# Zero matmuls on TensorE while it waits for the norm at the layer borders

## What was changed

A tile `idle` of zeros is added. At six borders TensorE multiplies it into a result bank that is free: before it waits for the sum of squares (`WARM_SUM`), before it waits for the diagonal (`WARM_ROOT`), and after the broadcast (`WARM_NORM`, not at the final norm). Between kv and ffn2 it does so 26 times (`WARM_KV`). The border ahead of ffn0 is left as it was. Nobody reads the results.

```diff
+WARM_SUM = {"mixA": 10, "ffn1": 17, "kv": 10, "mixB": 10, "ffn3": 17, "final": 13}
+WARM_ROOT, WARM_NORM, WARM_KV = 6, 12, 26
...
+        idle = sb(ctx, "idle", [P, S], BF16)
...
-        def pe_stats(pe, r):
-
+        def pe_keep_busy(n, bank=0):
+            for _ in range(n):
+                nc.tensor.matmul(ps[:, bank, :], idle[:, 0:P], idle[:], start=True, stop=True)
+
+        def pe_stats(pe, r, name=None):
+            bank = {"ffn1": 7, "ffn3": 3}.get(name, 0)
+            if name is not None:
+                if bank == 0:
+                    pe.wait_ge(pair_free, PAIR0["ffn3"] + FT + 5 if name == "final" else PAIR0[name] + 1)
+                pe_keep_busy(WARM_SUM[name], bank)
             pe.wait_ge(sum_done, 9 * (r + 1))
             for t in range(TT):
                 mm = nc.tensor.matmul(stat[:, t:t + 1], tmp[:, 2, t * P:(t + 1) * P], ones[:, 0:1],
                                       start=True, stop=True)
             mm.then_inc(stat_done, 1)
+            if name is not None:
+                pe_keep_busy(WARM_ROOT, bank)
             pe.wait_ge(diag_done, r + 1)
             nc.tensor.matmul(rb, ones[:], diag[:].rearrange("p t n -> p (t n)"),
                              start=True, stop=True).then_inc(rb_done, 1)
+            if name is not None and name != "final":
+                pe_keep_busy(WARM_NORM, bank)
...
+            nc.vector.memset(idle[:], 0.0).then_inc(setup, 1)
...
-            pe_stats(pe, ROUND["mixA"])
+            pe_stats(pe, ROUND["mixA"], "mixA")
             pe_mixer(pe, "mixA")
-            pe_stats(pe, ROUND["ffn1"])
+            pe_stats(pe, ROUND["ffn1"], "ffn1")
             pe_ffn(pe, 1)
-            pe_stats(pe, ROUND["kv"])
+            pe_stats(pe, ROUND["kv"], "kv")
             pe_kv(pe)
+            pe.wait_ge(pair_free, PAIR0["ffn2"] + 1)
+            pe_keep_busy(WARM_KV)
             pe_ffn(pe, 2)
...
```

More of the change, by code:

```diff
@@ L1519, in _ @@
         def _(pe):
-            pe.wait_ge(setup, 2)
+            pe.wait_ge(setup, 3)
             pe.wait_ge(consts_in, 16 * 4)
@@ L1525, in _ @@
             pe_ffn(pe, 0)
-            pe_stats(pe, ROUND["mixA"])
+            pe_stats(pe, ROUND["mixA"], "mixA")
             pe_mixer(pe, "mixA")
-            pe_stats(pe, ROUND["ffn1"])
+            pe_stats(pe, ROUND["ffn1"], "ffn1")
             pe_ffn(pe, 1)
-            pe_stats(pe, ROUND["kv"])
+            pe_stats(pe, ROUND["kv"], "kv")
             pe_kv(pe)
+            pe.wait_ge(pair_free, PAIR0["ffn2"] + 1)
+            pe_keep_busy(WARM_KV)
             pe_ffn(pe, 2)
-            pe_stats(pe, ROUND["mixB"])
+            pe_stats(pe, ROUND["mixB"], "mixB")
             pe_mixer(pe, "mixB")
-            pe_stats(pe, ROUND["ffn3"])
+            pe_stats(pe, ROUND["ffn3"], "ffn3")
             pe_ffn(pe, 3)
-            pe_stats(pe, ROUND["final"])
+            pe_stats(pe, ROUND["final"], "final")
 def class_order():
```

## The computation

```python
for layer in range(DEPTH):                       # DEPTH = 2
    if layer == N_A_LAYERS:                      # = 1: shared K/V for layer 1
        h_kv = modulate(rms_norm(x, kv_norm_g), kv_mod[:, 0], kv_mod[:, 1])
        kv_bands = shared_kv_bands(h_kv, kv_w, cos, sin)
    h = modulate(rms_norm(x, norm_g[layer, 0]), mod[:, 0, 0], mod[:, 0, 1])
    x = x + 0.5 * mod[:, 0, 2][:, None, :] * swiglu(h, w_gate[layer, 0], w_up[layer, 0], w_down[layer, 0])
    h = modulate(rms_norm(x, norm_g[layer, 1]), mod[:, 1, 0], mod[:, 1, 1])
    y = moba_mixer(...) if layer < N_A_LAYERS else dilated_mixer(...)
    x = x + mod[:, 1, 2][:, None, :] * y
    h = modulate(rms_norm(x, norm_g[layer, 2]), mod[:, 2, 0], mod[:, 2, 1])
    x = x + 0.5 * mod[:, 2, 2][:, None, :] * swiglu(h, w_gate[layer, 1], w_up[layer, 1], w_down[layer, 1])
return rms_norm(x, final_g)
```

## Baseline

| what | before |
|---|---|
| time, median of 3 | 2600.2 us (2595.76 to 2600.55) |
| span of the profiled execution | 2599.5 us |
| TensorE matmul busy | 2433.0 us, 94% |
| VectorE busy | 1375.7 us, 53% |
| ScalarE busy | 868.9 us, 33% |
| DMA, mean | 157 GB/s |

### Its profile

The page is one execution under the profiler, slowest core; times in us unless marked ns, Lnnn a source line. Parts: engine busy times, 40 slices in busy tenths (PEclk is TensorE's granted clock), DMA queues, the critical chain, the costliest instruction groups (busy, mean ns, idle before and its releaser), DMA issues. The chain is left out here.

```text
span 2599.5 us, 34555 instructions
## 1 busy us (share of the span) xinstructions
PE 2433.0 (94%) x12230; PEld 2050.8 (79%) x12230; DVE 1375.7 (53%) x2030; ACT 868.9 (33%) x1214; POOL 133.6 (5%) x125
## 2 busy tenths in 40 slices
PE   2999998999889999989999999998899989899998
PEld 1888886888768888879998888886688878788886
DVE  6555445566676554354445555445567666433333
ACT  2333223344443332232223333222344444333321
POOL 2000000211000000001111000000111000000000
PEclk9999998999889999999999999999899989899999
DMA  6555442655435554335555665435677873222232
GB/s 229 178 192 184 138 130 85 198 170 170 151 105 189 185 191 135 113 118 186 187 181 198 192 194 192 130 119 149 188 218 224 220 187 110 81 97 97 97 96 82
DMA packets 134496, 408.54 MB, mean 157 GB/s; under 512 B 16784, under 2 KB 17168, under 8 KB 134288
## 3 DMA queue, kind: packets, MB, share of 16 engines
q1 hardware_dynamic: 121360, 357.16, 45.0%
q0 software_dynamic: 13056, 50.33, 5.2%
HBM read 355.00 MB, written 52.43 MB: 157 GB/s over the span
## 5 line engine op out<-in xcount | busy, mean ns | idle before, releaser
L268 PE MATMUL ps<-h_hi,w_hi 128*128 128x512 f32 x2048 | 821.7, 401 | 41.4 <-DVE h_lo L663 25.1
L263 DVE TENSOR_TENSOR w_lo<-w_raw,w_hi 128x1024 fp32r<-128x1024 f32 (+2 forms) x388 | 471.6, 1216 | 667.1 <-ACT w_hi L259 666.8
L270 PE MATMUL ps<-h_hi,w_lo 128*128 128x512 f32 x2048 | 808.2, 395 | 0.0
L269 PE MATMUL ps<-h_lo,w_hi 128*128 128x512 f32 x2048 | 808.0, 395 | 0.0
L259 ACT CAST w_hi<-w_raw 128x1024 fp32r<-128x1024 f32 (+2 forms) x388 | 395.8, 1020 | 821.0 <-PE ps L270 817.9
L268 PEld LDWEIGHTS ps<-h_hi,w_hi 128*128 128x128 f32 x2048 | 391.7, 191 | 132.5 <-issue 36.2
L270 PEld LDWEIGHTS ps<-h_hi,w_lo 128*128 128x128 f32 x2048 | 390.4, 191 | 84.1
L269 PEld LDWEIGHTS ps<-h_lo,w_hi 128*128 128x128 f32 x2048 | 391.7, 191 | 75.4
L268 PE MATMUL ps<-act_hi,w_hi 128*128 128x512 f32 x704 | 275.5, 391 | 0.0
L270 PE MATMUL ps<-act_hi,w_lo 128*128 128x512 f32 x704 | 274.1, 389 | 0.0
L269 PE MATMUL ps<-act_lo,w_hi 128*128 128x512 f32 x704 | 273.9, 389 | 0.0
(11 more groups left out here) (87 smaller groups left out, 2381.6 us busy)
## 6 DMA issues: line engine op xcount, KB each, us to landing
w_raw<-gate_up SPq DMA_DIRECT2D x176, 512.0 KB, 3.6
ada_raw<-ada SPq DMA_DIRECT2D x160, 512.0 KB, 4.5
w_raw<-down SPq DMA_DIRECT2D x80, 512.0 KB, 3.5
w_raw<-kv_w SPq DMA_DIRECT2D x48, 512.0 KB, 3.6
w_raw<-mixa_w SPq DMA_DIRECT2D x34, 512.0 KB, 3.9
w_raw<-mixb_w SPq DMA_DIRECT2D x34, 512.0 KB, 4.0
kb<-rot_st POOLq DMA_DIRECT2D x12, 1024.0 KB, 5.1
vb<-v_out POOLq DMA_DIRECT2D x12, 1024.0 KB, 4.9
```

Source lines behind the costliest of these rows:

```text
L263: eng.tensor_tensor(w_lo[:, slot, 0:n], w_raw[:, slot, 0:n], w_hi[:, slot, 0:n].bitcast(F32), ALU.subtract).then_inc(w_lo_done[slot], 2)
L268: nc.tensor.matmul(out_ap, l_hi, r_hi, start=start, stop=False, skip_group_check=skip)
L269: nc.tensor.matmul(out_ap, l_hi, r_lo, start=False, stop=False, skip_group_check=skip)
L270: return nc.tensor.matmul(out_ap, l_lo, r_hi, start=False, stop=stop, skip_group_check=skip)
```

## Measured

The edit hardly moved the run time (-0.42%).

| | before | after |
|---|---|---|
| time, median of 5 | 2599.53 us (2595.76 to 2600.55) | 2588.57 us (2587.23 to 2588.79) |
| span of the profiled execution | 2599.5 us | 2586.0 us |
| mean granted clock | 0.970 | 0.984 |
| TensorE matmul busy | 2433.0 us | 2457.5 us |

The ratio is 0.9958, with a 95% interval of 0.9948 to 0.9969. That is 11 us less, with 8 to 13.5 us inside the interval.

The account below looks back on a forecast made before the run. TensorE was taken to bound the kernel. Savings of 6 us (broadcast), 1.2 us (norm sums) and 7 us (first tiles) sum to 14 us, less 2 us for weight splits: 12 us, so 2588 us, range 2580 to 2597.

Parts of the forecast that it names:

- the work in the waits would hold the clock: At the borders, zero passes fill TensorE's waits, twelve taking 2.6 us against 2.54 us, so the clock should stay at 1.00.
- broadcast at six borders: The two-pass broadcast of the inverse norm, 2.03 us before, is halved, saving about 1.0 us at each border, 6 us.
- eight norm sums at mixA, ffn1, ffn3: Sums taking 1.86 us at the fallen clock save about 0.4 us at three borders, 1.2 us; a table load hides part.
- first tiles of ffn1, kv, ffn2, ffn3: Some 9 to 14 passes leave half clock; VectorE's pace holds the gain to 1.3 to 2.1 us a border, 7 us.
- first tiles of the mixers: At both mixers nothing is gained from the first tiles, since VectorE is the slower side anyway.
- given back by kv's weight splits: Weight splits that come due just after kv's first tile take 2 us off the gain.
- One reading behind the sum: A 65 us feed-forward stretch holds 297 passes of 512 columns, 0.22 us each at full clock; zero passes estimated the same.
- The strongest way to be slower: At six borders zeros do not hold the clock and padding delays real work, about 2632 us; slower by over 0.2%: 0.06.
- The second half of the argument: Padding at 0.43 us a pass before real work: 28 passes, 12.0 us against 6.5 us; 5.5 us lost at five borders.

## Looking back

### Why the prediction was right

The change takes 11 us off because the zero passes keep TensorE's granted clock at 1.00 through the layer borders, where it used to fall to 0.50. Forecast were 2588 us; measured were 2588.57 us. A border is the stretch between two stages (mixA, ffn1, kv, ffn2, mixB, ffn3, final norm) in which TensorE waits for the norm: the sums of squares, the broadcast of the inverse norm, and then the first k tiles (128 features each), which VectorE makes one by one.

**The clock is the cause, and this is shown.** The prediction said that the work in the waits would hold the clock. In the kernel after, it stays at 1.00 from the last real work of a stage to the first tiles of the next at all six borders inside the kernel and through the final broadcast; before, its mean over a border was 0.71 to 0.85. With the same zero passes at 32 columns instead of 512, and everything else kept, the clock fell to 0.50 again, the broadcast ahead of kv took 2.03 us instead of 1.13 us, and the kernel took 2599.85 us, the time of the kernel before (2599.15 us beside it). The Trainium skill ("TensorE: Matmul & The Clock Gate", section "What's actually happening") describes the half rate as the default that activity releases; the trace agrees, with 1.00 and 0.50 as the two levels and the fall in the waits.

**The terms of the sum.** What the forecast was added up from, and what the two profiled executions differ by:

| term | forecast | measured |
|---|---|---|
| broadcast at six borders | 6 us | 5.5 us (0.95, 0.95, 0.91, 0.82, 0.95, 0.93) |
| eight norm sums at mixA, ffn1, ffn3 | 1.2 us | 1.3 us |
| first tiles of ffn1, kv, ffn2, ffn3 | 7 us | 7.25 us (1.40, 2.24, 1.40, 2.21) |
| first tiles of the mixers | 0 | 0.1 us |
| given back by kv's weight splits | -2 us | -0.8 us |
| sum at the borders | 12 us | 13.3 us |

The norm sums were quick already at three borders (1.05 us at kv's, mixB's and the final one), since the clock fell only after them. The first tiles were rightly held to VectorE's pace. At ffn1, kv and ffn3 it delivers a k tile every 1.45 us, TensorE needs 2.6 us for its six passes at half clock and 1.4 us at full clock, so beyond 1.45 us a quicker TensorE gains nothing. The forecast gave the two mixers nothing here because VectorE is the slower side, and that held too: at mixA its tiles come 1.85 us apart, and TensorE catches up with them before the last one even when it starts at half clock; at mixB TensorE has three passes per tile, 1.3 us at half clock, against tiles 1.45 us apart. So the mixers gained only in sums and broadcast.

One reading behind the sum was slightly off. The 0.22 us per pass came from a 65 us stretch with 297 matmuls, but 16 of these are short ones of 128 columns; the full passes there start 0.227 us apart. The zero passes start 0.216 us apart, so nothing in the sum depends on it.

**The mis-sized term.** The forecast took 2 us off for weight splits (VectorE has to split each weight unit in two parts before TensorE can use it) that come due just after kv's first tiles. The mechanism is there and its size was 0.8 us. When kv's first pair of result tiles was done, the border had gained 3.1 us (0.9 us in the broadcast, 2.24 us in the tiles); at the next pair only 2.3 us were left. The waits of TensorE in the kernel after, over kv's first tiles, have one row, which the same stretch before does not have:

```profile
PE ps L275 <- DVE w_lo L270: 0.6, 1, 0.6
```

It accounts for 0.6 of the 0.8 us. VectorE's split of that weight unit begins only once the norm's last tile and a reduction are done:

```profile
1136.79 1.22 DVE L645 TENSOR_REDUCE mod_sum<-ps 128x8 f32<-128x1024 f32 x1
...
1138.31 1.23 DVE L270 TENSOR_TENSOR w_lo<-w_raw,w_hi 128x1024 fp32r<-128x1024 f32 x1
...
1139.66 0.38 PE L275 MATMUL ps<-w_hi,h_hi 128*128 128x256 f32 x1 [0.59 <-DVE w_lo L270]
```

**What the sum does not tell.** The borders give 13.3 us, the medians 11.0 us. Both lie in the interval of the ratio (8 to 13.5 us). The attention of mixA took 295.9 us after and 294.2 us before, in one profiled execution each; it took 295.9 us without the passes after the broadcast and 295.8 us with twice as many, but 293.4 us with only those and 294.0 us with passes of 32 columns. The granted clock goes with it. Over this stretch its mean was 0.94 in the three kernels with about 295.9 us, 0.95 in the two with about 294.1 us and 0.96 in the one with 293.4 us; before and after read:

```profile
453.12:747.29 294.17, 262.94 (x1547) 0.95 0.51 160
...
450.21:746.14 295.93, 268.25 (x1563) 0.94 0.50 159
```

The three slower ones are those whose clock stayed at 1.00 through mixA's sums and broadcast. What lowers the clock inside the attention was not isolated, and there is one execution of each, so whether 1.8 us of the gain is regularly lost there stays open. So the forecast lies within 1 us of the median partly by luck: the 1.2 us that it took off too much for the weight splits cover part of the 2.3 us that the borders gained and the median does not show, and it started from 2600.2 us, 0.7 us above the median that the kernel before came to (2599.53 us), which made up for most of the 1.0 us by which 12 us was too much.

**The other side.** The strongest way to be slower was that zeros do not hold the clock and the padding then runs at half clock in front of real work. Here they did hold it. The second half of the argument is real, but smaller than its price: with the passes before the sum and the diagonal left out, so that the clock fell before the remaining twelve, these delayed ffn1's first tile by 1.3 us and not 2.6 us, since the clock rose while they ran, and that kernel took 2594.7 us, still below the kernel before. Too much padding costs too: with 24 passes instead of twelve after each broadcast the kernel took 2595.6 us.

Where the gain comes from among the waits is less even than the sum suggests. Without the twelve passes after the broadcast the kernel took 2589.6 us, only 1.0 us more than with them, though the borders of its profiled execution lost 2.6 us: filling the waits for the sum and the diagonal was enough to hold the clock at ffn1, though not at kv, mixA, mixB and ffn3.

### What to carry to other kernels

Where TensorE waits a few microseconds between two stages that it bounds, look at the granted clock across the wait and at the start-to-start time of the first passes after it; what runs at 0.50 is what filler work can give back, but only as far as the engine that feeds those passes allows. Filler has to give TensorE work and not only instructions: here passes of 512 columns held the clock, and as many passes of 32 columns did not. It should end when the awaited operand is there: filler that was 2.6 us too long at five borders cost 5 us there and 7 us in the median, and filler that starts once the clock is down delays the real work. Fill the earliest waits of a border first, since they protect what follows: with only the waits for sum and diagonal filled (and that ahead of ffn2) the kernel took 2589.6 us, with only the wait after the broadcast filled (and that ahead of ffn2) 2594.7 us.

### What the runs showed of the hardware

- The clock stayed at 1.00 through waits that were filled with passes on a matrix of zeros alone. At full clock these start 0.216 us apart: 24 of them after a broadcast took 5.34 us, the last one 0.38 us long, and (5.34 - 0.38) / 23 is 0.216. The Trainium skill ("TensorE: Matmul & The Clock Gate", section "Wait — 56ns, not 53.3ns?") gives 215.7 ns for 512 columns; the trace agrees. The real passes in float32r, each with its own weights, start 0.227 us apart.
- With no passes after the broadcast, a wait of 2.54 us behind six zero passes and the broadcast let the clock fall ahead of kv (to 0.50, with the next passes 0.4 us and more apart) and not ahead of ffn1 (1.00), in one execution.
- The broadcast in float32, two records in the trace, goes from 2.03 to 1.13 us with the clock, and the eight one-column sums from 1.86 to 1.05 us.
